# Second MLP layer as Strassen's seven block products, with the MLP in quarters

## What was changed

The second layer takes seven products per step instead of eight. A step is one pair of output blocks by eight contraction blocks (two units of weights), the tokens in two halves of 256. The blocks of the 2 x 2 scheme are: weights by output block and by even or odd contraction block, activations by even or odd hidden block and token half. GpSimd makes four sums of weight blocks per step (`add_weights`), VectorE three sums (four tiles) of activations per pair of hidden blocks (`sum_m`), and ScalarE and VectorE split the sums as they split the plain blocks: 3.5 units of "pieces" per step where there were two units, and seven tiles of 256 per pair of hidden blocks where there were four. Each of the seven products has four contraction tiles, three matmuls each, of 256 columns. Products that share a result accumulate in the same PSUM bank (`a`, `b`, `c`), whose value between them ScalarE copies out (`keep`); VectorE combines them and adds them to `xT` in eight operations (`post_...`).

The MLP goes in four quarters of eight hidden blocks instead of two halves of sixteen. The first two up units of the next quarter are multiplied ahead of the second layer of each quarter; the last quarter has none ahead. Split pieces have five buffers instead of two. Up products use four PSUM banks instead of eight. The last step finishes the two token halves of its last outputs one product apart, where before the last block was made once per half.

The diff, cut to its core; the lines taken out are those of the stage shown above, and the host's reordering of the weights is left out.

```diff
+TAIL_QUARTERS = 4
+def tail_steps():
+    for q in range(TAIL_QUARTERS):
+        for i in range(2 if q else 0, DB):
+            yield "up", q, i
+        if q + 1 < TAIL_QUARTERS:
+            yield "up", q + 1, 0
+            yield "up", q + 1, 1
+        for p in range(DB // 2):
+            yield "down", q, p
+TAIL_STEPS = list(tail_steps())
+TAIL_UNIT, TAIL_PIECE = {}, {}
+_unit = _piece = DB
+for _step in TAIL_STEPS:
+    TAIL_UNIT[_step], TAIL_PIECE[_step] = _unit, _piece
+    _unit, _piece = _unit + (1 if _step[0] == "up" else 2), _piece + (1 if _step[0] == "up" else 4)
+N_TAIL, N_PIECES = _unit, _piece
...
+    def freed_at(self, n):
+        if n in self.of:
+            j = self.of[n][1]
+            return self.freed.at(n - j + (2, 1, 3, 4)[j])
+        return self.freed.at(n + 1)
...
+    def source(self, n, sums):
+        if n in self.plain:
+            return self.unit(self.plain[n])[0]
+        step, j = self.of[n]
+        u = TAIL_UNIT[step]
+        if j == 0:
+            return self.unit(u)[0]
+        if j == 3:
+            return self.unit(u + 1)[0][:, HALF:]
+        return sums[:, 2 * j - 2:2 * j, :].rearrange("p a n -> p (a n)")
...
+        w = Pieces(k, st, 5)
+        m_hi, m_lo = (k.sb("mlp_" + x, [P, 4, 7, 2 * P], st, F32R) for x in ("hi", "lo"))
...
+        hid = k.A[:, 0:4, :].rearrange("p (n u) t -> p n u t", n=2)
+        quads = k.A[:, 0:4, :].rearrange("p (n u) (e t) -> p n (u e) t", n=2, e=2)
+        tsum = k.A[:, 4:6, :].rearrange("p b (e t) -> p (b e) t", e=2)
+        kept = k.A[:, 6:8, :].rearrange("p b (e t) -> p (b e) t", e=2)
+        E1, E5, U2, U3 = (kept[:, i, :] for i in range(4))
+        sums = k.B[:, 2:6, :]
...
+        def produced(n):
+            if n < 0:
+                return DB + 2
+            kind = TAIL_STEPS[n][0]
+            return min(TAIL_PIECE[TAIL_STEPS[n]] + (2 if kind == "up" else 6), N_PIECES - 1)
+        def new_pieces(n):
+            return list(range(produced(n - 1) + 1, produced(n) + 1))
...
+                def down(q, p):
+                    n, base = downs["down", q, p], TAIL_PIECE["down", q, p]
+                    def multiply(out, piece, half, idx, start, rs=range(4)):
+                        for r in rs:
+                            if p == 0:
+                                pe.wait_ge(m_rested.sem, m_rested.at(3 * (4 * q + r) + (1 if idx == B11 else 2 if idx in (B21, B22) else 3)))
+                            at = half * HALF + r * P
+                            mm = product(pe, out, w.parts(base + piece, at, at + P), (m_hi[:, r, idx, :], m_lo[:, r, idx, :]),
+                                         start and r == 0, r == 3, skip_group_check=True)
+                        return mm
+                    parts = ((range(3),), (range(3, 4),)) if p == 0 and q + 1 == TAIL_QUARTERS else ((range(4),),)
+                    for first, (rs,) in enumerate(parts):
+                        ends = rs.stop == 4
+                        if not first:
+                            w.ready(pe, base)
+                            if n:
+                                pe.wait_ge(posted.sem, posted.at(8 * n - 6))
+                        mm = multiply(a_bank, 0, 0, B11, True, rs)
+                        if ends:
+                            mm.then_inc(made.sem, made.up())
+                        if not first:
+                            w.ready(pe, base + 1)
+                            if n:
+                                pe.wait_ge(posted.sem, posted.at(8 * n - 4))
+                        mm = multiply(b_bank, 1, 0, T2, True, rs)
+                        if ends:
+                            mm.then_inc(made.sem, made.up())
+                        if n and not first:
+                            pe.wait_ge(posted.sem, posted.at(8 * n - 1))
+                        mm = multiply(c_bank, 1, 1, T1, True, rs)
+                        if ends:
+                            mm.then_inc(w.freed.sem, w.freed.up())
+                    pe.wait_ge(copied.sem, copied.at(2 * n + 1))
+                    multiply(a_bank, 0, 1, B21, False).then_inc(w.freed.sem, w.freed.up())
+                    w.ready(pe, base + 2)
+                    pe.wait_ge(posted.sem, posted.at(8 * n + 1))
+                    multiply(b_bank, 2, 0, T3, False).then_inc(made.sem, made.up())
+                    def fourth():
+                        w.ready(pe, base + 3)
+                        if n:
+                            pe.wait_ge(posted.sem, posted.at(8 * n))
+                        else:
+                            pe.wait_ge(m_added.sem, m_added.at(1))
+                        multiply(d_bank, 3, 0, T4, True).then_inc(w.freed.sem, w.freed.up())
+                    if n + 1 == len(downs):
+                        fourth()
+                    pe.wait_ge(copied.sem, copied.at(2 * n + 2))
+                    multiply(c_bank, 2, 1, B22, False).then_inc(w.freed.sem, w.freed.up())
+                    if n + 1 < len(downs):
+                        fourth()
...
+                    if kind == "up":
+                        nth, piece = DB * q + i, TAIL_PIECE[kind, q, i]
+                        w.ready(pe, piece)
+                        if nth >= 4:
+                            pe.wait_ge(relu_done.sem, relu_done.at(nth - 3))
                         for kt in range(DB):
+                            mm = product(pe, k.ps[:, nth % 4, :], w.parts(piece, kt * P, (kt + 1) * P), (h[0][:, kt, :], h[1][:, kt, :]), kt == 0, kt == DB - 1)
+                        mm.then_inc(w.freed.sem, w.freed.up())
+                    else:
+                        if q == 0 and i == 0:
+                            pe.wait_ge(mod_done.sem, mod_done.at(DB))
+                            mod_sums(k, pe, wm[:, 0, :], bank=MOD_BANK).then_inc(m_ready.sem, m_ready.up())
+                        down(q, i)
...
+                def cast_m(pair, c):
+                    q, r = divmod(pair, 4)
+                    if q:
+                        w.wait(act, TAIL_PIECE["down", q - 1, DB // 2 - 1] + 3)
+                    if c == 0:
+                        act.wait_ge(h_done.sem, h_done.at(2 * pair + 1))
+                        act.copy(m_hi[:, r, B11, :], quads[:, pair % 2, 0, :]).then_inc(m_cast.sem, m_cast.up())
+                    elif c == 1:
+                        act.wait_ge(h_done.sem, h_done.at(2 * pair + 2))
+                        act.copy(m_hi[:, r, B21:B22 + 1, :], quads[:, pair % 2, 2:4, :]).then_inc(m_cast.sem, m_cast.up())
+                    else:
+                        act.wait_ge(m_summed.sem, m_summed.at(3 * pair + 3))
+                        act.copy(m_hi[:, r, T1:, :], tsum[:, :, :]).then_inc(m_cast.sem, m_cast.up())
+                def keep(to, bank, n, last_read):
+                    if n:
+                        act.wait_ge(posted.sem, posted.at(8 * (n - 1) + last_read))
+                    act.copy(to, bank).then_inc(copied.sem, copied.up())
...
+                for n, step in enumerate(TAIL_STEPS):
+                    kind, q, i = step
+                    pieces = new_pieces(n)
+                    if kind == "up":
+                        nth = DB * q + i
+                        for x in pieces:
+                            w.round(act, x, sums, summed)
+                        w.wait(act, TAIL_PIECE[step])
+                        if nth >= 4:
+                            act.wait_ge(m_rested.sem, m_rested.at(3 * (nth // 2 - 1)))
+                        act.activation(hid[:, nth // 2 % 2, nth % 2, :], k.ps[:, nth % 4, :], ACT.Relu).then_inc(relu_done.sem, relu_done.up())
+                        if i % 2 == 0 and not (q and i == 0):
+                            if closes(n) is not None:
+                                for c in range(3):
+                                    cast_m(closes(n), c)
+                            cast_m(nth // 2, 0)
+                        elif closes(n) is not None:
+                            cast_m(closes(n), 1)
+                            cast_m(closes(n), 2)
+                        if q == 0 and 3 <= i < 7:
                             act.wait_ge(mod_done.sem, mod_done.at(i - 1))
                             load_mod(act, i + 1)
+                    else:
+                        d, base = downs[step], TAIL_PIECE[step]
+                        act.wait_ge(made.sem, made.at(3 * d + 1))
+                        keep(E1, a_bank, d, 4)
+                        for x in pieces[:1]:
+                            w.round(act, x, sums, summed)
+                        w.wait(act, base + 1)
+                        keep(E5, c_bank, d, 6)
+                        for x in pieces[1:]:
+                            w.round(act, x, sums, summed)
+                        if q + 1 == TAIL_QUARTERS and i:
+                            square_x(2 * i - 2)
+                            square_x(2 * i - 1)
...
+                def add_weights(step):
+                    d, u = downs[step], TAIL_UNIT[step]
```

(172 more changed lines are left out.)

228 lines of the change are left out of this document (93 added, 135 removed).

## What the kernel has to compute

```python
D_MODEL, SEQ, D_FF = 1024, 512, 4 * 1024

def rmsnorm_2(x, g):
    xf = x.astype(F32)
    y = xf * lax.rsqrt(jnp.mean(xf * xf, axis=-1, keepdims=True) + NORM_EPS)
    return (y * g.astype(F32)).astype(x.dtype)

def sq_relu_mlp(h, w1, w2):
    return jnp.square(jax.nn.relu(h @ w1)) @ w2      # w1 (1024, 4096), w2 (4096, 1024)
...
        x = x + g1 * y
        x = x + g2 * sq_relu_mlp(modulate(x, norm2_g[l], sh2, sc2), w_mlp1[l], w_mlp2[l])
...
    return rmsnorm_2(x, final_norm_g)
```

## Baseline

| what | before |
|---|---|
| time, median of 3 runs (lowest to highest) | 1907.15 us (1905.52 to 1910.77) |
| span of the profiled execution, slowest core | 1907.8 us |
| mean granted TensorE clock | 0.978 |
| PE, DVE, ACT, POOL busy over the whole span | 94%, 52%, 34%, 18% |
| 1640 to 1700 us (inside the MLP): PE, DVE, ACT, POOL busy | 60.0, 18.0, 11.7, 0.0 of 60 us |
| 1880 to 1908 us (the end): PE, DVE busy | 19.2, 14.5 of 28 us |

### Its profile

The page is one execution under the profiler, slowest core; times in us unless marked ns, Lnnn a source line. Parts: engine busy times, 40 slices in busy tenths (PEclk is TensorE's granted clock), DMA queues, the critical chain, the costliest instruction groups (busy, mean ns, idle before and its releaser), DMA issues. The chain is left out here.

```text
span 1907.8 us, 44979 instructions
## 1 busy us (share of the span) xinstructions
PE 1794.9 (94%) x19187; PEld 1327.8 (70%) x19187; DVE 996.6 (52%) x1844; ACT 652.1 (34%) x1233; POOL 350.4 (18%) x508
## 2 busy tenths in 40 slices
PE   6999989999989979999989999989998999999998
PEld 5777667777766763343357776767777787888887
DVE  7666445555467641121177865756667674323334
ACT  5455443534323222221145632021212343213421
POOL 1000054524344421101000000013222011001100
PEclk9999999999999979989999999999998999999999
DMA  6222111101149579999971213510001423332331
GB/s 228 81 92 75 58 62 42 37 31 42 53 133 366 189 290 380 409 408 407 409 267 56 67 34 126 182 56 15 25 11 62 166 90 121 99 99 89 99 99 45
DMA packets 76430, 267.18 MB, mean 140 GB/s; under 512 B 11408, under 2 KB 13840, under 8 KB 74832
## 3 DMA queue, kind: packets, MB, share of 16 engines
q1 hardware_dynamic: 65040, 236.02, 34.2%
q10 hardware_dynamic: 5616, 15.99, 2.4%
q0 software_dynamic: 5584, 12.40, 1.8%
HBM read 250.27 MB, written 21.50 MB: 142 GB/s over the span
## 5 line engine op out<-in xcount | busy, mean ns | idle before, releaser
L218 DVE TENSOR_TENSOR weights_lo<-ring,weights_hi 128x1024 fp32r<-128x1024 f32 (+1 forms) x134 | 165.7, 1239 | 146.5 <-ACT weights_hi L214 146.5
L214 ACT CAST weights_hi<-ring 128x1024 fp32r<-128x1024 f32 (+1 forms) x134 | 137.0, 1025 | 240.3 <-PE ps L244 228.4
L243 PE MATMUL ps<-wide_b_round,weights_hi 128*128 128x512 f32 (+1 forms) x368 | 135.4, 368 | 0.0
L242 PE MATMUL ps<-mlp_hi,weights_hi 128*128 128x512 f32 (+1 forms) x327 | 121.3, 371 | 1.2 <-DVE weights_lo L218 1.1
L244 PE MATMUL ps<-mlp_hi,weights_lo 128*128 128x512 f32 (+1 forms) x327 | 120.5, 368 | 0.0
L243 PE MATMUL ps<-mlp_lo,weights_hi 128*128 128x512 f32 (+1 forms) x327 | 120.4, 368 | 0.0
L242 PE MATMUL ps<-wide_a_round,weights_hi 128*128 128x512 f32 x216 | 91.7, 424 | 0.6 <-DVE wide_b_round L735 0.6
L242 PE MATMUL ps<-h_tail,weights_hi 128*128 128x512 f32 x232 | 91.4, 394 | 0.7 <-DVE weights_lo L218 0.6
L244 PE MATMUL ps<-h_tail,weights_lo 128*128 128x512 f32 x232 | 91.1, 393 | 0.0
L243 PE MATMUL ps<-h_tail_rest_round,weights_hi 128*128 128x512 f32 x232 | 90.4, 390 | 0.0
L4589 POOL TENSOR_TENSOR h_scaled<-h_scaled 128x512 f32<-128x512 f32 x32 | 33.8, 1056 | 297.9 <-ACT h_scaled L4563 297.9
(11 more groups left out here) (694 smaller groups left out, 4195.1 us busy)
## 6 DMA issues: line engine op xcount, KB each, us to landing
ring<-stream_in SPq DMA_DIRECT2D x207, 512.0 KB, 3.4
moe_ring<-stream_in SPq DMA_DIRECT2D x112, 512.0 KB
wide_b<-stream_in SPq DMA_DIRECT2D x32, 512.0 KB
w_mod<-w_mod_in ACTq DMA_DIRECT2D x24, 512.0 KB, 6.6
xT<-w_mod_in SPq DMA_DIRECT2D x16, 512.0 KB, 4.3
gates_parked<-gates_late SPq DMA_DIRECT2D x14, 256.0 KB, 2.6
na_rel<-rel_in POOLq DMA_DIRECT2D x4, 640.0 KB, 4.2
xT<-xT_in SPq DMA_DIRECT2D x4, 512.0 KB, 5.8
```

Of the source, the lines that this page charges most:

```text
L214: act.copy(self.hi[:, i % self.n, at:], w[:, at:]).then_inc(self.cast.sem, self.cast.up())
L218: ins = eng.tensor_tensor(self.lo[:, i % self.n, at:], self.unit(i)[0][:, at:], self.hi[:, i % self.n, at:], ALU.subtract)
L242: pe.matmul(out, left[0], right[0], start=start, stop=False, **kw)
L243: pe.matmul(out, left[0], right[1], start=False, stop=False, **kw)
```

## Measured

New time over old: 1.009, so slower.

The changed kernel takes 1923.81 us (median of 4 runs, 1920.66 to 1926.48), the kernel before 1906.34 us (4 runs): a ratio of 1.009, with a 95% interval of 1.0067 to 1.0113. It is slower, by 17.5 us of the medians. The profiled execution took 1926.03 us and has a span of 1924.2 us, the one before 1907.8 us. So the traces have 16.4 us to account for.

A forecast was written before the change was run, and what follows sets the result against it. The prediction took matmuls to bound the MLP: 13.4 us saved, less about 10 us of waits in steps, at joints and at the end, a net gain of 3 to 4 us, giving 1903 us, 1895 to 1915 us in 8 of 10 cases.

The forecast's parts named there:

- 13.4 us less of matmuls: MLP second layer: sixteen steps of seven products give back 12.8 us, the last old block 0.6 us, if PE never waits.
- 3 us of waits in the steps of the second layer: Second-layer steps: PE may wait 0.1 to 0.3 us a step for VectorE, some 3 us in all.
- 6 us where its quarters begin: About 3 us where second products begin and squares join late, about 3 us ahead of the last quarter's products.
- 1 us at the end: Very end of the kernel: both token halves finishing almost together costs about 1 us.
- the ring: Second-layer step: PE's third product, VectorE's sum, three roundings and ScalarE's casts wait in a circle, about 10 to 10.4 us.
- some 8 us in the forecast: VectorE's load in each 10.1 us step: 3.5 units rounded off and eight sums, about 8 us.
- The way to the other side: VectorE and GpSimd slow each other, or ring takes 11.5 us: sixteen steps lose 10 us, joints 7 us; about 1924 us.
- slower: Whole kernel slower by over 0.3%: chance 0.26.
- 3 us for the last pair's activations: Ahead of the last quarter's products: squaring, sums, cast and rest unhidden, GpSimd's four weight sums before that square; about 3 us.

## Review

### Why the prediction was wrong

The forecast was 1903 us, a gain of 3 to 4 us, with a range of 1895 to 1915 us. It was made of 13.4 us less of matmuls against about 10 us of new costs: 3 us of waits in the steps of the second layer, 6 us where its quarters begin, 1 us at the end. The kernel took 1923.8 us, 17.5 us more than before.

**The main cause is that GpSimd's weight sums block VectorE.** VectorE makes the rests of the weights (what is left of a value after ScalarE's cast) for TensorE, and the additions that free TensorE's PSUM banks, while TensorE makes the products that VectorE adds: a ring. In these traces VectorE's operations with two inputs in SBUF wait while one of the sums runs. With the sums alone cut to 8 columns, and every cast, rest, addition and matmul kept, the second layer fell from 187.1 to 166.6 us and the kernel to 1904.25 us (ratio to the kernel before 0.998, interval 0.996 to 1.0004). With the sums made in full but read by nothing, it stayed at 184.9 us and 1927.16 us. So 20.5 us of the second layer come with the sums, and only some 2.2 us because they come late. VectorE's durations agree: four kinds of its operations with two inputs in SBUF were together 22.8 us longer in the changed kernel than with narrow sums, at the same counts. (With narrow sums the kernel comes close to the forecast of 1903 us, but not by the forecast's sum: its end still takes 16.4 us.)

**How it is seen to be blocking.** With VectorE's additions cut to 8 columns, the same addition took 0.23 us with GpSimd idle and 1.12 us when it fell into a sum, while one with an input in PSUM ran inside the same sum in 0.21 us. The sums are held in turn: 1.30 us for one that went first, 2.27 us for the next, held behind a rest of the weights. In the changed kernel a 256-wide addition with both inputs in SBUF took 701 ns on average, one with an input in PSUM 475 ns; with narrow sums they took 480 and 477 ns. The Trainium skill states this rule on its page "SBUF — State Buffer", section "Who interferes with whom": a VectorE instruction with two SBUF inputs contends with a GpSimd instruction that reads SBUF, and one with at most one SBUF input, outside the modes that use both port pairs, does not. This case's traces agree on both halves of it, with the 701 against 480 ns and the 475 against 477 ns above.

**The step that failed was the size of the ring.** The prediction named VectorE's queue rightly: TensorE's third product waits for an addition of the step before, that one stands behind three rests, these behind ScalarE's casts. (In the trace TensorE waited 3.8 us for such additions and 8.0 us for rests of the same queue.) It counted 10 to 10.4 us round the ring, from 1.24 us for a rest, 0.45 us for an addition and 1.03 us for a cast, each read where VectorE and GpSimd hardly ran together, and gave GpSimd's sums no term in it. A step took 11.2 us on average in the middle two quarters, and 10.1 us with the sums narrow. Side by side with the sums, 1024-wide rests straight from the landed units took 1.41 us on average and half-wide ones 1.11 instead of 0.69 us, and the four sums of a step took 1.34 to 2.11 us on average, 6.3 us a step together. Waits and half-clock matmuls came to 25.8 us in the second layer where the prediction had 9. With the sums narrow they are 5.3 us, and VectorE is busy for 7.6 us a step, as against some 8 us in the forecast and 9.2 us in the changed kernel: the count was not too low for the instructions alone.

**The way to the other side that the prediction named is what happened.** It said that VectorE and GpSimd might slow each other, and put that at 1924 us. That the kernel took 1923.8 us is partly luck: that sum had 16 us of loss in the second layer and its joints and 1 us at the end, and the traces show 10.8 and 6.3 us. It gave slower a chance of 0.26, though none of its rows showed the two at work side by side; in the window it read inside the MLP, GpSimd was busy for 0.0 of 60 us. Its range left this case out.

**VectorE's volume is a condition, not the cause by itself.** Its additions cut to 8 columns with the sums whole gave 175.4 us for the second layer and 1912.7 us: 11.7 of the 25.8 us, less than half, came back, where the narrow sums gave back 20.5. The ring overflows when its own work and the blocking meet.

**The gain of the matmuls was sized rightly.** Matmuls of 256 columns ran at 0.12 us, the floor of 161.3 us was nearly reached with the sums narrow (40.4 us per quarter in the middle two), and the plain eight products in the new order took 174.4 us and the kernel 1908.9 us (ratio 1.0001). So Strassen's scheme is worth 13 us of TensorE's time here, and costs 25.8 us of waiting. (Against the 176.3 us of the kernel before, the floor is 15.0 us lower; that stretch also held 1.4 us of the first token half's norm.)

**The end was mis-sized.** The prediction had 1 us for the two token halves that finish almost together; from the last product to the end the kernel takes 16.7 us against 10.4. In the kernel before, the first half's norm ran beside the second half's products. The plain second layer in the new order shows 14.7 us, so 4.3 of the 6.3 us go with the order and are not Strassen's. Taking away VectorE's three late sums of squares, or finishing both sums before either spread, saved 1.0 us each in the traces, less than the times can resolve. The rest of the split was not isolated.

**The waits at the joints.** Ahead of the last quarter's second layer the prediction had 3 us for the last pair's activations; TensorE waited 3.4 us there, and 2.3 us with narrow sums. It did not count what such a pause costs afterwards. In the changed kernel, after the wait of 1.72 us at 1701.4 us, the windows (us, length, busy us of PE, PEld, DVE, ACT and POOL, granted clock, DMA) show the granted clock at 0.89 for 1 us and then at half (1.2 GHz) for 3 us, with matmuls 0.21 us apart:

```profile
...
1704.40:1707.40 3.00, 3.00 (x16) 3.00 (x15) 2.32 (x5) 0.00 (x0) 2.70 (x2) 0.50 0.01 4
...
```

Matmuls that started 0.14 to 0.25 us after one another instead of 0.12 add up to 7.6 us in the second layer, most of them at half clock. That is part of the 25.8 us.

### What to carry to other kernels

An algorithm that saves matmuls by adding sums pays in the engines that feed TensorE: count their load per step at the new pace, and count VectorE and GpSimd as one engine wherever VectorE's instructions have two inputs in SBUF. Here a duration read where the other of the two was idle was a floor, not a price; and before sums are put on GpSimd, look at whether VectorE is in the ring that TensorE waits for. Half the columns were not half the time either: 0.120 against 0.227 us, which left 13 us of the 22 us (an eighth of 174.4) that the scheme seems to save.

### What the runs showed of the hardware

- A small instruction was held about as long as larger ones: an addition of 8 columns lost 0.9 us (1.12 against 0.23 us), one of 256 columns 0.6 us (1.12 against 0.48) and one of 512 columns 1.0 us (1.77 against 0.74), and the first of these ended with the sum that it had met. Operations on a PSUM input kept their 410 and 475 ns (413 and 477 with narrow sums).
- A pause of the same length does not always cost the clock: after 1.72 us of waiting in the second quarter it fell to half, after 1.72 us in the third quarter, at 1791.6 us, the clock stayed at 1.00 for the whole stretch. The runs do not show what decides it.
- The first layer's matmuls of 512 columns came every 0.233 us in the changed kernel (44.80 us for 192), and in the first half before (78.15 us for 336), but every 0.229 us in the second half before (87.91 us for 384) and in the kernel with the plain second layer in the new order (43.97 us for 192). That is about the 1.4 us of the first layer; why it differs stays open.
